# First FFN of each layer: eight gate and up rows of the second tile within the first tile, in a ring of 37 slots

**Trace summary.** How to read it: one execution, slowest core, us unless ns; L and a number is a source line. 1 busy time by engine, 2 the same in 40 slices (tenths; PEclk the granted TensorE clock), 3 DMA queues, 4 the chain that set the end, 5 groups by cost and what they waited for, 6 DMA issues and landing times.

```text
span 5552.4 us, 76685 instructions; the slowest of 8 cores (5528.1 to 5552.4 us)
## 1 busy us (share of the span) xinstructions
PE 5434.4 (98%) x25240; PEld 2457.8 (44%) x25240; DVE 2220.1 (40%) x2690; ACT 1601.4 (29%) x2696; POOL 723.8 (13%) x1483
## 2 busy tenths in 40 slices
PE   7999999999999999988999999999899999999998
PEld 3444444444444444433444444444444444444444
DVE  1333323667322222392222223777644422222228
ACT  1222222333221112261211122666543322111124
POOL 1100001111100000161000001111211110000013
PEclk9999999999999999999999999999999999999999
DMA  9322225655521111798211125232577661111158
GB/s 191 96 86 80 84 86 119 145 132 137 123 76 46 46 59 58 154 286 180 76 46 46 63 64 133 71 70 69 93 168 181 167 154 63 67 46 48 61 132 257
DMA packets 562121, 591.45 MB, mean 107 GB/s; under 512 B 411856, under 2 KB 428240, under 8 KB 561744
## 3 DMA queue, kind: packets, MB, share of 16 engines
q1 hardware_dynamic: 532064, 482.70, 30.0%
q0 software_dynamic: 29680, 103.85, 11.7%
HBM read 373.64 MB, written 217.06 MB: 106 GB/s over the span
## 4 chain that ended last, share of the span: by engine, by line
PE 90%; DMA 4%; DVE 2%; issue 1%; SPq 1%; ACT 1%; POOL 1%; another core or an unknown queue 0%; DVEq 0%; POOLq 0%; ACTq 0%
PE ps L783 43%; PE ps L797 22%; PE ps L1011 4%; PE ps L819 4%; PE ps L916 4%; PE ps L998 4%; PE ps L923 4%; PE ps L858 2%; PE ps L832 2%; DMA wring<-wpk 2%; PE ps L974 1%; PE ps L983 1%; SPq L1553 1%; DMA xs<-xb 1%; DMA wring<-scr 0%
## 5 line engine op out<-in xcount | busy, mean ns | idle before, releaser
L783 PE MATMUL ps<-scr,wring 128*128 128x512 bf16 x11264 | 2444.1, 380 | 16.8 <-DMA wring<-wpk 9.9
L783 PEld LDWEIGHTS ps<-scr,wring 128*128 128x128 bf16 x11264 | 1102.4, 98 | 1353.4 <-issue 30.7
L797 PE MATMUL ps<-wring,scr 128*128 128x512 bf16 x5632 | 1230.2, 381 | 17.2 <-DMA wring<-wpk 17.1
L1283 DVE TENSOR_TENSOR scr<-scr,ps 128x512 bf16<-128x512 f32 x704 | 483.0, 687 | 1675.7 <-PE ps L783 1674.9
L1114 ACT ACTIVATE scr<-ps 128x512 f32<-128x512 f32 x704 | 419.5, 597 | 1788.8 <-PE ps L783 1776.6
L797 PEld LDWEIGHTS ps<-wring,scr 128*128 128x128 bf16 x5632 | 551.6, 98 | 690.7 <-issue 34.0
L1397 POOL TENSOR_SCALAR stat<-stat 128x1 f32<-128x1 f32 x512 | 175.3, 342 | 4112.1 <-ACT junky L1132 2987.4
L1218 DVE SCALAR_TENSOR_TENSOR ps<-ps,stat,gr 128x1024 f32<-128x1024 f32 x192 | 248.2, 1292 | 870.3 <-POOL stat L1400 870.3
L1209 DVE SCALAR_TENSOR_TENSOR xo<-xb,stat,gr 128x1024 bf16<-128x1024 f32 x256 | 328.4, 1283 | 349.1 <-POOL stat L1400 331.0
L1132 ACT ACTIVATE junky<-ps 128x1024 bf16<-128x1024 f32 x192 | 196.5, 1024 | 914.0 <-PE ps L797 682.8
L1060 ACT ACTIVATE junkx<-xb 128x1024 bf16<-128x1024 f32 x256 | 269.8, 1054 | 537.0 <-DVE xb L1222 531.0
(11 more groups left out here) (72 smaller groups left out, 2948.0 us busy)
## 6 DMA issues: line engine op xcount, KB each, us to landing
xs<-xb SPq DMA_DIRECT2D x224, 512.0 KB, 2.8
xb<-xs SPq DMA_DIRECT2D x224, 512.0 KB, 6.8
wring<-wpk POOLq DMA_DIRECT2D x190, 512.0 KB, 14.8
xn<-xo SPq DMA_DIRECT2D x252, 256.0 KB, 2.4
xb<-x SPq DMA_DIRECT2D x64, 512.0 KB, 5.5
os<-wring SPq DMA_DIRECT2D x32, 512.0 KB, 3.1
y<-xb SPq DMA_DIRECT2D x32, 512.0 KB, 4.1
gr<-norm_g SPq DMA_DIRECT2D x16, 512.0 KB, 12.5
```

Of the source, the lines that this page charges most:

```text
L783: ins = pe.matmul(psum[:, b + g], wt[:, k * P:(k + 1) * P], xn[0][:, k], start=k == 0, stop=k == KC - 1)
L797: ins = pe.matmul(psum[:, b + hf], hid[:, f, n * P:(n + 1) * P], wt[:, hf * 512:(hf + 1) * 512], start=f == 0, stop=f == FC - 1)
L1283: dve.tensor_tensor(out=hid[:, s[3]], in0=sg[c % 2], in1=psum[:, b + 1], op=ALU.mult).then_inc(S["hh"], 1)
```

**Old kernel.**

| | before |
|---|---|
| median of 3 timed runs | 5838.53 us (5587.52 to 5883.1) |
| the profiled execution, its own time | 5553.91 us |
| its span on the slowest core | 5552.4 us |
| spans of the eight cores | 5528.1 to 5552.4 us |
| TensorE busy (matmul) | 5434.4 us, 98% of the span |
| VectorE, ScalarE, GpSimd busy | 40%, 29%, 13% |
| chain that ended last: TensorE, DMA | 90%, 4% |
| weight loads (`wring<-wpk`) | 190 of 512 KB, 14.8 us median from issue to landing |

**Task.**

```python
def swiglu(x, w_gate, w_up, w_down):
    return (jax.nn.silu(x @ w_gate) * (x @ w_up)) @ w_down
...
def reference(x, p, norm_g, ...):
    for i in range(DEPTH):                       # DEPTH = 2
        g = norm_g[i]
        h = swiglu(rmsnorm(x, g[FFN1_PRE]), ffn1_w_gate[i], ffn1_w_up[i], ffn1_w_down[i])   # D_FF = 2816
        x = x + 0.5 * rmsnorm(h, g[FFN1_POST])
        xn = rmsnorm(x, g[MIX_PRE])
        h = short_conv_mixer(xn, ...) if i % N_MIXERS == 0 else retention_mixer(xn, ...)
        x = x + rmsnorm(h, g[MIX_POST])
        h = swiglu(rmsnorm(x, g[FFN2_PRE]), ffn2_w_gate[i], ffn2_w_up[i], ffn2_w_down[i])
        x = x + 0.5 * rmsnorm(h, g[FFN2_POST])
        gate = jax.nn.sigmoid(rmsnorm(x, g[PLE_PRE]) @ ple_w_gate[i])
        e = (p[i] @ ple_w_proj[i]) * gate
        x = x + rmsnorm(e, g[PLE_POST])
    return x
```

**Modification.** Two rooms of 4 slots are set aside in the ring, one for each first FFN, and the ring has 37 slots. A room holds the transposed input of tile 1 and eight rows of tile 1's hidden values. Within tile 0 of sub-layer 4 the input of tile 1 is loaded at row 0 and its rows 0 to 7 follow the rows 8 to 15 of tile 0. In sub-layer 0 the blocks of tile 1 are normed at rows 7 to 10 of tile 0 and loaded transposed at row 11; rows 0 to 2 of tile 1 follow the rows 19 to 21 of tile 0, and rows 3 to 7 come after them, ahead of the down product. Tile 1 then starts with row 8. The room is freed after tile 1. The scratch for DMA descriptors is given as 4096 bytes where no size was given before.

```diff
@@ -60,12 +60,14 @@
 def retb_units():
     return [("rg", c) for c in range(4 * H)] + [("ro", c) for c in range(4 * H)]
 
-NSLOT = 34
+NSLOT = 37
 SCRA0 = 4
 SCRA = 10
 SCRB = 4
 NPX = 5
 
+EARLY = 8
+
 def weight_plan():
     plan = []
 
@@ -73,12 +75,14 @@
         assert len(units) % 2 == 0
         plan.extend(("w", tuple(units[i:i + 2]), stage) for i in range(0, len(units), 2))
 
+    plan.append(("s", ("x1", 0), 0, 4))
     w(0, ffn_units(0, 1))
     w(1, conv_units())
     w(2, ffn_units(0, 2))
     w(3, ple_units(0))
     plan.append(("s", "p0", 3, 4))
     plan.extend(("s", ("px", 0, t), 3, 2) for t in range(NPX))
+    plan.append(("s", ("x1", 4), 4, 4))
     w(4, ffn_units(1, 1))
     w(5, reta_units())
     plan.append(("s", "a0", 5, SCRA0))
@@ -196,22 +200,46 @@
         for t in range(NT):
             end = t == NT - 1
             tile_pace(t)
+            early = i in LATE and t == 0
+            if early:
+                need_unit(("x1", i))
             for f in range(FC):
-                for g in (0, 1):
-                    need_unit(("gu", w, l, f, g))
-                add("gu", i, t, f)
-                if end:
+                if not (i in LATE and t == 1 and f < EARLY):
                     for g in (0, 1):
-                        done(("gu", w, l, f, g))
-                tick()
-                if i == 0 and not end:
+                        need_unit(("gu", w, l, f, g))
+                    add("gu", i, t, f)
+                    if end:
+                        for g in (0, 1):
+                            done(("gu", w, l, f, g))
+                    tick()
+                if early and i == 4:
+                    if f == 0:
+                        add("xn", i, 1)
+                    if 8 <= f < 8 + EARLY:
+                        add("gu", i, 1, f - 8)
+                if early and i == 0:
+                    if 3 <= f < 7:
+                        add("xl", "pre", 0, NB + f - 3)
+                    if 7 <= f < 11:
+                        add("pre", NB + f - 7)
+                    if f == 11:
+                        add("xn", i, 1)
+                    if 19 <= f < 22:
+                        add("gu", i, 1, f - 19)
+                if i == 0 and not end and not early:
                     if f % 3 == 2 and f < 12:
                         add("xl", "pre", 0, (t + 1) * NB + f // 3)
                     if f % 3 == 2 and 8 <= f < 18:
                         add("pre", (t + 1) * NB + (f - 8) // 3)
                 if f >= 13 and f % 2 == 1 and f < 21:
                     add("xl", "res", i, t * NB + (f - 13) // 2)
-            if not end:
+            if early and i == 0:
+                for f in range(3, EARLY):
+                    add("gu", i, 1, f)
+                    tick()
+            if early:
+                pass
+            elif not end:
                 add("xn", i, t + 1)
             else:
                 nxt()
@@ -231,6 +259,8 @@
                 later(1, "tail", i, t * NB + n)
                 if n < NB - 1:
                     tick(not (end and quiet))
+            if i in LATE and t == 1:
+                done(("x1", i))
 
     def conv(i, nxt):
         for t in range(NT):
@@ -420,7 +450,7 @@
 def xn_buffer(i, tag):
     kind = SUBS[i][0]
     if kind == "ffn":
-        return 0
+        return 2 if i in LATE and tag == 1 else 0
     if kind == "conv":
         return tag % 2
     if kind == "ple":
@@ -443,7 +473,7 @@
         self.xb, self.xl_before, self.xout = {}, {}, {}
         self.xn = {}
         self.pair, self.freed = {}, []
-        xbs, xouts, xns = [], [0] * 4, [0, 0]
+        xbs, xouts, xns = [], [0] * 4, [0, 0, 0]
 
         def take(key, *frees):
             n = len(self.freed)
@@ -571,6 +601,8 @@
 
         if name in ("p0", "p1"):
             return [("pm", self.pm[sub_of("ple", int(name[1]), 0), NBLK - 1])]
+        if name[0] == "x1":
+            return [("dn", self.dn[name[1], 1, NB - 1])]
         if name[0] == "px":
             return [("pm", self.pm[sub_of("ple", name[1], 0), name[2] * NB + NB - 1])]
         n = 4 * NT * H
@@ -584,7 +616,7 @@
 
 def build(T=SEQ):
     assert T == SEQ
-    nc = bass.Bass("TRN2", target_bir_lowering=False)
+    nc = bass.Bass("TRN2", target_bir_lowering=False, dynamic_dma_scratch_size=4096)
     ring = Ring()
     steps = schedule(ring)
     C = Counts(steps, ring)
@@ -668,6 +700,12 @@
     xn = [scr_b16(0, KC, TT), scr_b16(8192, KC, TT)]
 
     hid = scr_b16(8192, FC, TT)
+
+    x1 = {i: room_b16(("x1", i), 0, KC, TT) for i in LATE}
+    h1 = {i: room_b16(("x1", i), 8192, EARLY, TT) for i in LATE}
+
+    def hidden(i, t, f):
+        return h1[i][:, f] if i in LATE and t == 1 and f < EARLY else hid[:, f]
     sg = [scr_f32(8192 + FC * TT * 2 + j * TT * 4, TT) for j in range(2)]
 
     CVO = 16384
@@ -738,7 +776,7 @@
     s_xin = [enter(nc.semaphore("s_xin%d" % j)) for j in range(4)]
     s_xout = [enter(nc.semaphore("s_xout%d" % j)) for j in range(4)]
     s_xno = [enter(nc.semaphore("s_xno%d" % j)) for j in range(2)]
-    s_xni = [enter(nc.semaphore("s_xni%d" % j)) for j in range(2)]
+    s_xni = [enter(nc.semaphore("s_xni%d" % j)) for j in range(3)]
     s_px = [enter(nc.semaphore("s_px%d" % j)) for j in range(NPX)]
     s_gr = [enter(nc.semaphore("s_gr%d" % j)) for j in range(3)]
     s_ktm = [enter(nc.semaphore("s_ktm%d" % j)) for j in range(2)]
@@ -769,6 +807,7 @@
         def gate_up(i, t, f):
             _, l, w, _, _ = SUBS[i]
             b = pair_of(("gu", i, t, f))
+            xt = x1[i] if C.xn.get((i, t), (0, 0))[0] == 2 else xn[0]
             if f == 0 and (i, t) != (0, 0):
                 s, n = C.xn[i, t]
                 pe.wait_ge(s_xni[s], n)
@@ -780,7 +819,7 @@
                     landed(("gu", w, l, f, g))
                 wt = unit(("gu", w, l, f, g))
                 for k in range(KC):
-                    ins = pe.matmul(psum[:, b + g], wt[:, k * P:(k + 1) * P], xn[0][:, k], start=k == 0, stop=k == KC - 1)
+                    ins = pe.matmul(psum[:, b + g], wt[:, k * P:(k + 1) * P], xt[:, k], start=k == 0, stop=k == KC - 1)
                 ins.then_inc(S["up" if g else "gate"], 1)
 
         def down(i, t, n, f0, f1):
@@ -794,7 +833,7 @@
                 pe.wait_ge(S["hh"], C.gu[i, t, f])
                 wt = unit(("dn", w, l, f))
                 for hf in range(2):
-                    ins = pe.matmul(psum[:, b + hf], hid[:, f, n * P:(n + 1) * P], wt[:, hf * 512:(hf + 1) * 512],
+                    ins = pe.matmul(psum[:, b + hf], hidden(i, t, f)[:, n * P:(n + 1) * P], wt[:, hf * 512:(hf + 1) * 512],
                                     start=f == 0, stop=f == FC - 1)
                 if f == FC - 1:
                     ins.then_inc(S["dn"], 1)
@@ -1280,7 +1319,7 @@
                 b = pair_of(s)
                 dve.wait_ge(S["up"], c)
                 dve.wait_ge(S["sg"], c)
-                dve.tensor_tensor(out=hid[:, s[3]], in0=sg[c % 2], in1=psum[:, b + 1], op=ALU.mult).then_inc(S["hh"], 1)
+                dve.tensor_tensor(out=hidden(*s[1:]), in0=sg[c % 2], in1=psum[:, b + 1], op=ALU.mult).then_inc(S["hh"], 1)
             elif k == "post":
                 i, bi = s[1:]
                 t, n = divmod(bi, NB)
@@ -1518,7 +1557,9 @@
             t = tag
             if kind == "ffn":
 
-                if tag > 0:
+                if b == 2:
+                    room_free(("x1", i))
+                elif tag > 0:
                     sp.wait_ge(S["up"], C.gu[i, tag - 1, FC - 1])
                 elif SUBS[i - 1][0] == "conv":
                     sp.wait_ge(S["ci0"], C.ci[i - 1, NT - 2, KC - 1])
@@ -1550,7 +1591,7 @@
                     sp.wait_ge(S["rg"], C.rg[tag - NT - 1, 4 * H - 1])
                 t = tag if tag < NT else tag - NT
             stored(i, t)
-            sp.dma_start_transpose(out=xn[b], in_=xn_d[t * TT:(t + 1) * TT, :]).then_inc(s_xni[b], 16)
+            sp.dma_start_transpose(out=x1[i] if b == 2 else xn[b], in_=xn_d[t * TT:(t + 1) * TT, :]).then_inc(s_xni[b], 16)
 
         def load_px(l, t):
             for o in ring.room["px", l, t]["before"]:
```

**Predicted.** TensorE, busy for 98% of the span, was taken as the bound. Layer 0 at 0 and layer 1 at about 10 us won gave 0.2%; from runs of 5587.5 and 5553.9 us it expected 5565 us, range 5530 to 5870 us.

**Outcome.** The kernel now needs 1.1% more time.

| | before | after |
|---|---|---|
| timed executions | 5585.73 to 5883.1 us (5 runs) | 5645.63 to 6551.32 us (5 runs), median 6409.28 us; one more at 5653.29 us |
| ratio after / before | | 1.0112, 95% interval 1.0082 to 1.0141 |
| beside each other once more | 5548.72 to 5553.33 us (5 runs) | 5650.09 and 5655.86 us (2 runs) |

On one chip beside each other the kernel took 5653.0 us (the mean of two) where the kernel before took 5550.9 us (the mean of five): 102 us, or 1.8%, more. The profile after is shown for core 4, whose granted clock was 0.987; core 4 of the kernel before spans 5539.2 us.

A forecast was written before the change was run, and what follows sets the result against it.

The forecast's parts named there:

- the sum: Whole kernel: layer 0 changes by 0, layer 1 wins about 10 us net; together about 10 us, 0.2%.
- TensorE is the bound and only its gaps can be won: Whole kernel: TensorE is busy for 98% of the span and its matmuls stay as they are.
- The early rows are long enough to cover the waits for weights: Layer 0, first FFN tile: eight early rows are 28.7 us of matmuls and could cover 18.2 us lost.
- In layer 1 the input has long been stored: Layer 1, first FFN: tile 1's input is already stored; about 10 us net won from TensorE's waits and clock dips.
- In layer 0 TensorE stands some 20 us for the input: Layer 0: input lands near 118 us, TensorE reaches the first early row at about 97 us and waits some 20 us.
- 0, give or take 12: Layer 0's net change in us: what was recovered is spent on standing for tile 1's input.
- The room takes one of the five loads started ahead, for a few us: Layer 1: the room in the ring displaces one of five loads started ahead, costing a few us.
- The smaller descriptor scratch holds up weight loads: Weight loads: the smaller scratch delays them, part of a slower case ending near 5600 us.
- the strongest way to a slower kernel: Tile 1's transpose lands at 135 us, not 118 us, and the smaller scratch holds up weight loads; ends near 5600 us.

**Why the prediction was wrong.**

Forecast was a gain of about 10 us, nothing in layer 0 and 10 us in layer 1, by rows of tile 1 placed within tile 0 (early rows) that fill TensorE's waits for weights. Measured was a kernel 1.1% slower in the first comparison and 102 us (1.8%) slower beside the kernel before on one chip. The main cause is one mechanism in two places: the transposed load of tile 1's input, on SyncE's queue, ran while the FFN's weight loads stood in GpSimd's queue. The two queues shared the DMA engines packet for packet (in layer 1 3106 against 3103 in 70 us, in layer 0 1710 against 1705 in 40 us), and the transpose's packets carried 0.26 KB where the loads' carried 3.64 KB. It landed only when the loads had drained, and TensorE, which takes its rows in order, stood at the first early row for 40.6 us in layer 0 and 75.0 us in layer 1. With both waits taken away (layer 1's transposed load issued about 110 us earlier, ahead of most weight loads, and layer 0's 11 loads of down weights held back until the transposed input had landed) the kernel took 0.9999 of the time before (0.9978 to 1.002).

The times of 5645.63 to 5655.86 us lie inside the range of 5530 to 5870 us and within the 2% that had a chance of 0.91. That is luck: the range was that wide for the scatter of the runs (its upper end lies below the 5883 us that it names, and the median of all executions, 6409.28 us, above it), and no term of the sum led to a loss.

- **TensorE is the bound and only its gaps can be won.** Right: 25240 matmuls before and after, and 5431.3 us of busy time after the change, 5434.4 us before; the gaps grew.
- **The early rows are long enough to cover the waits for weights.** Right. The down product no longer waited at all. With the transposed inputs on time, or nearly so, layer 0's first two tiles ended 8.5 us earlier and layer 1's took 8.4 us less than before, where the prediction had 18 us to be won in layer 0 and 10 us in layer 1.
- **"In layer 1 the input has long been stored", so the early rows find it there.** This is the step that failed, and it cost most. Stored it was; but it still had to be read back transposed, and that wait was put at nothing. The load was issued at 2536 us, behind the stores of the sub-layer before on SyncE's queue, together with a burst of weight loads, held its queue for 84.2 us and landed 99.9 us after its issue; TensorE waited 75.0 us. No price had been put on it, though the kernel before showed the same transpose holding the queue while weights streamed, for 37.9 us in layer 0 and for 29.2 us in layer 1. There it delayed nothing in layer 1: it landed at 2607.9 us, and tile 1 began at 2623.6 us, behind the down product of tile 0. Issued about 110 us earlier than with the change, in the sub-layer before, it held the queue for 10.7 us, the wait was gone, and the kernel took 5578 to 5585 us instead of 5650 to 5656.
- **In layer 0 TensorE stands some 20 us for the input.** The mechanism was right and the size was half: 40.6 us. The issue came at 83.5 us (80 forecast), but the 37.9 us for which the transpose holds the queue were carried over from an issue at 104.7 us, when part of the loads had landed. Issued earlier it met more of them and held the queue for 53.6 us. With the 11 down loads held back it held the queue for 20.1 us and TensorE waited 5.6 us. So on core 4 an issue 23 us earlier (83.5 against 106.5 us) brought the landing forward by only 6 us: it landed at 139.1 us (83.5 + 55.6), before the change at 145.2 us (106.5 + 38.7). Layer 0 lost 27 us, outside "0, give or take 12".
- **The room takes one of the five loads started ahead, for a few us.** Four were left, 29 of the 33 loads came in the burst, and the longest wait for weights in layer 1 was 5.6 us after and 2.7 us before. With the ring, the rooms and the smaller scratch but no early rows the kernel took 1.0011 of the time before (0.9998 to 1.0024). Right, and small.
- **The smaller descriptor scratch holds up weight loads.** Named as part of the strongest way to a slower kernel, ending near 5600 us. It was not seen: the same 1.0011 holds the scratch too, 13 us at most by its interval. The other half of that sentence, layer 0's transpose landing at 135 us, was what happened (139 us). That a stall could come in layer 1 too, the larger part of the loss, was not named.

The clock adds little: in the stall of layer 1, with no matmul running, the granted clock fell to 0.50, TensorE's 1.2 GHz level, and came back with the work (0.97). Stretches of the kernel after on core 4 (start and end, length, busy time of TensorE, its weight loads, VectorE, ScalarE and GpSimd, then granted clock, DMA share, GB/s):

```profile
2540.00:2560.00 20.00, 17.29 (x74) 7.19 (x73) 2.75 (x4) 2.57 (x5) 8.47 (x16) 0.94 1.03 184
...
2600.00:2620.00 20.00, 0.00 (x0) 0.00 (x0) 0.00 (x0) 0.00 (x0) 0.00 (x0) 0.50 1.07 176
...
2640.00:2660.00 20.00, 20.00 (x91) 8.90 (x90) 3.56 (x6) 3.58 (x6) 0.00 (x0) 0.97 0.04 14
```

The first early row took 6.0 us and the next 3.6 us, so some 2.4 us of the 69.7 us that layer 1 lost are the clock's. From 2600 to 2620 us nothing in the core computed, while DMA was full.

**What to carry to other kernels.**

Work that is brought forward to fill a wait brings its input forward too: price that load in the traffic that it will meet, not in the traffic of its old place. A transfer in small packets that shares the DMA engines with a queue of large ones landed here only when that queue had run dry, so issue it before the burst, or hold back those loads that are needed last. An engine that takes its work in order should meet filler only where its input is sure to be there; otherwise the filler stops the work that was ready.

**What the runs showed of the hardware that was not expected.**

The transpose was slow beside queued loads of another queue and not behind transfers of its own: issued among plain loads and stores of SyncE's queue, with that queue, the transpose included, at 84.6% of the engines' time, it landed 12.7 us after its issue; against queued weight loads it took 99.9 us. Most of that time it also held SyncE's queue: the loads of `xb` behind it were issued at 2620.7 us, 84 us after it. Once the loads had drained it was fast: in layer 0 it moved 2230 packets from 134 to 140 us, after 1710 in the 40 us before. And the descriptor scratch of 4096 bytes, with the whole ring layout, cost 0.1% (1.0011, 0.9998 to 1.0024), though 29 weight loads are issued in one burst of some 17 us (2532 to 2549 us in the kernel after).
